# Holding back the last weight transfers of a streamed encoder block until the third transfer ahead has landed

## The chip, the cores and the metric

The kernel runs on all 8 cores of one Trainium2 chip. The metric is device time in microseconds (us) of the slowest core. Each core computes 128 of the 1024 rows of the sequence, and each core reads all of the weights for itself, so nothing is exchanged between cores.

## The reference, cut to what matters

```python
xn = rmsnorm(x, norm_mix_g)                      # x: 1024 x 1024 float32
proj = xn @ w_in                                 # 1024 x 2048: h, gate_b, gate_c, v
y_conv = gate_b * causal_conv3(gate_c * h)
y_pool = per group: (trailing mean(v) - v) @ pool_w, times pool_scale
x = x + concat(y_conv, y_pool) @ w_out           # 1024 x 1024
xn = rmsnorm(x, norm_mlp_g)
hid = square(relu(xn @ w_ff1))                   # 1024 x 4096
x = x + hid @ w_ff2                              # 4096 x 1024
return rmsnorm(x, norm_final_g)
```

All arithmetic is float32. The weights are by far the largest operand: some 46 MB, read once by each core.

## The kernel before, in words

**Blocks, pieces and transfers.** The weights are cut into 176 blocks of 128 rows by 512 columns (256 KB each) and stand in memory in the order in which TensorE uses them. A piece is 1, 2 or 4 neighbouring blocks that are split and multiplied together; there are 79 pieces, numbered from 0. A transfer is one DMA that brings one or more pieces to SBUF; there are 50 transfers, numbered from 0 to 49, all issued by SyncE (SP) in this order. Transfers 24 to 38 carry 4 blocks (1 MB) each. From block 156 on, where `BLOCKS - START[first] <= SHORT_TRANSFERS`, each piece is a transfer of its own: transfers 39 to 47 carry 2 blocks (512 KB, pieces 68 to 76) and transfers 48 and 49 carry 1 block (256 KB, pieces 77 and 78). These eleven transfers are the last 20 blocks.

**The ring of raw blocks.** A transfer writes to the tensor `raw`, a ring of 32 blocks (8 MB). Before it issues transfer t, SP waits until the blocks that lay in the same slots before have been used (`w_lo_ready`, the count of pieces that VectorE has finished), and until transfer t - 12 has been used, since the landing semaphores `raw_landed` are a ring of twelve (`LANDINGS`). Each of the sixteen DMA queues adds 1 to the semaphore when its share of the transfer is there; 16 means that all of it has landed. SP issues in order, so whatever stands behind a waiting transfer waits as well. After the last transfer SP has only the two last stores of the result to issue.

**The split.** Each piece passes two engines before TensorE uses it. ScalarE (ACT) waits for the transfer and writes the rounded high part `w_hi` (line 427); VectorE (DVE) waits for that and writes the rest, `w_lo = raw - w_hi` (line 544). Both go to rings of 20 blocks, and a slot of them comes free when TensorE has finished the piece in it (`piece_done`). Both engines also do the normalizations, the squared ReLU and the splitting of the activations between the pieces, in an order written out by hand.

**TensorE.** For each block it does three matmuls of 512 columns (line 804): high by high, low by high and high by low. The order of the pieces is in-projection, out-projection, and then the MLP in eight chunks of 512 hidden columns, where the first MLP matrix is three chunks ahead of the second at the end. Pieces 68 to 78 belong to the second MLP matrix (`ff2`). Pieces 72 and 73 and the last three, 76 to 78, are multiplied in halves of 256 columns (line 819, `quarter_pass`). The last three are interleaved by hand in `last_products`: eight matmuls of piece 76 and four of piece 77 need only `w_hi`; then four need `w_lo` of piece 76; then four need `w_hi` of piece 78, two `w_lo` of piece 77 and, as the very last, two `w_lo` of piece 78. Behind them follows the final normalization (lines 699 to 732) and the store.

Of the kernel before, what the change touches and what calls it, by code (L numbers as in the profile page):

```python
# [73 lines left out]
START = [sum(p.nk for p in PIECES[:n]) for n in range(len(PIECES) + 1)]  # L74
BLOCKS = START[-1]
# [17 lines left out]
def transfers():  # L93

    out = [range(n, n + 1) for n in range(V_END + 1)]
    out += [range(V_END + 1, V_END + 3), range(V_END + 3, H_END + 2)]
    first = H_END + 2
    while first < len(PIECES):
        size = 2 * TRANSFER_BLOCKS if START[first] in LONG_TRANSFERS else TRANSFER_BLOCKS
        if BLOCKS - START[first] <= SHORT_TRANSFERS:  # L100
            size = PIECES[first].nk
        end = first + 1
        while START[end] - START[first] < size:
            end += 1
        assert START[end] - START[first] == size
        out.append(range(first, end))
        first = end
    return out


TRANSFERS = transfers()
TRANSFER_OF = {n: t for t, group in enumerate(TRANSFERS) for n in group}

LAST_PIECES = range(FF2_END[CHUNKS - 1][0] + 1, len(PIECES))
# [14 lines left out]
LANDINGS = 12  # L129
# [37 lines left out]
def freed_by(n, ring):  # L167

    return sum(START[m] < START[n + 1] - ring for m in range(n))
# [6 lines left out]
def build(nc):  # L176
# [12 lines left out]
    with ExitStack() as ctx:  # L189
# [3 lines left out]
        def sem(name):  # L193
            return ctx.enter_context(nc.semaphore(name))
# [45 lines left out]
        raw_landed = [sem(f"raw_landed{s}") for s in range(LANDINGS)]  # L240
# [26 lines left out]
        def source(group):  # L267
            return weights[(START[group.start] - 1) * P * WIDE:(START[group.stop] - 1) * P * WIDE].rearrange("(p f) -> p f", p=P)

        def in_raw(first, stop):  # L270
            at = START[first] % RAW_BLOCKS
            return slice(at * WIDE, (at + START[stop] - START[first]) * WIDE)
# [62 lines left out]
        @block.sync  # L335
        def _(sp):
            def load(t):
                group = TRANSFERS[t]
                freed = freed_by(group.stop - 1, RAW_BLOCKS)
                if t >= LANDINGS:  # L340
                    freed = max(freed, TRANSFERS[t - LANDINGS].stop)
                if freed:
                    sp.wait_ge(w_lo_ready, freed)
                sp.dma_start(raw[:, in_raw(group.start, group.stop)], source(group)).then_inc(raw_landed[t % LANDINGS], 16)  # L344

            sp.dma_start(front_and_raw[:, REST:FRONT + WIDE], head_in).then_inc(raw_landed[0], 16)
            load(1)
            load(2)

            def load_x_t_rest(i):  # L350
                at = slice((REST_PARTS[i].start - PAIR) * T, (REST_PARTS[i].stop - PAIR) * T)
                sp.dma_start(front_and_raw[:, at], x_t_rest_in[:, at]).then_inc(x_t_rest_landed[i], 16)  # L352

            load_x_t_rest(0)
            load(3)
            load(4)
            load_x_t_rest(1)
            for t in range(V_HALF + 1, TRANSFER_OF[H_END + 1] + 1):
                load(t)
            sp.dma_start(pool_map_head[:, :], map_in).then_inc(pool_map_landed, 16)  # L360
            for t in range(TRANSFER_OF[H_END + 1] + 1, len(TRANSFERS)):
                load(t)
            for i, at in enumerate(QUARTERS):
                sp.wait_ge(scaled, i + 1)
                sp.dma_start(out[:, at], result[:, at]).then_inc(stored, 16)
            sp.wait_ge(stored, 16 * (1 + len(QUARTERS)))
# [50 lines left out]
        def _(act):  # L417
# [3 lines left out]
            def split_hi(n):  # L421
                t = TRANSFER_OF[n]
                if n == TRANSFERS[t].start:
                    act.wait_ge(raw_landed[t % LANDINGS], 16 * (t // LANDINGS + 1))
                if freed_by(n, SPLIT_BLOCKS):
                    act.wait_ge(piece_done, freed_by(n, SPLIT_BLOCKS))
                nc.scalar.activation(w_hi[:, in_split(n)], raw[:, in_raw(n, n + 1)], ACT.Copy).then_inc(w_hi_ready, 1)  # L427
# [611 lines left out]
```

## Time and profile before

| what | us |
|---|---|
| time before, median of 3 runs | 160.23 (160.19 to 160.67) |
| the profiled execution, its own time | 160.48 |
| span of its slowest core (core 5) | 158.6 |
| span of the eight cores | 157.4 to 158.6 |
| TensorE busy (matmuls) on core 5 | 148.9 |
| VectorE busy | 127.8 |
| ScalarE busy | 116.7 |
| GpSimd busy | 11.8 |

The time of an execution is made of the span of its slowest core and 1.9 us that lie outside the span (160.48 less 158.6). Rows of the trace count from the start of the span of core 5. A row of a timeline or of the chain can stand for several instructions in a row (x48). The granted TensorE clock was 0.986 to 0.995 of full speed over the eight cores.

### The profile page before, as it was taken

The page shows a single profiled execution, that of the slowest core. Times are in us where ns is not written, and L with a number is a line of the kernel's source. Part 1 is how long each engine was busy: PE and PEld are TensorE (multiplying, and loading weights), DVE is VectorE, ACT ScalarE, POOL GpSimd, SP SyncE. Part 2 cuts the span into 40 slices and gives each one's busy share as a digit, 9 for nine tenths or more (in the row PEclk, how much of TensorE's full clock was granted, in tenths as well). Part 3 has the DMA queues.
Part 4 walks back from the last instruction along what each step waited for, and adds up shares of the span by engine and source line. Part 5 has one row for each costly group of instructions (what it writes and reads, how often), then busy time and mean ns, then how long its engine had stood idle before and what let it go on. Part 6 is the DMA issues. An engine that isn't in the chain of part 4 may idle for free.

```text
span 158.6 us, 2607 instructions; the slowest of 8 cores (157.4 to 158.6 us)
## 1 busy us (share of the span) xinstructions
PE 148.9 (94%) x710; PEld 122.1 (77%) x710; DVE 127.8 (81%) x154; ACT 116.7 (74%) x151; POOL 11.8 (7%) x26
## 2 busy tenths in 40 slices
PE   6989989999999999999999999999999999999930
PEld 6758856888878888788888888888888888889820
DVE  0657476978888989999996996999896689999852
ACT  3377258699798929598789959797786899797331
POOL 4384006000000000000000000000000000000020
PEclk9999999999999999999999999999999999999997
DMA  5899999999999999999999999999999999992003
GB/s 145 222 301 333 328 319 352 345 347 329 353 333 341 351 355 331 351 351 331 335 312 353 333 331 314 327 353 314 351 335 331 353 354 329 333 343 101 0 0 132
DMA packets 8077, 47.77 MB, mean 301 GB/s; under 512 B 896, under 2 KB 1280, under 8 KB 3968
## 3 DMA queue, kind: packets, MB, share of 16 engines
q1 hardware_dynamic: 7920, 47.35, 89.0%
q10 hardware_dynamic: 144, 0.26, 0.4%
q8 instruction: 6, 0.10, 0.3%
q14 instruction: 7, 0.06, 0.1%
HBM read 47.09 MB, written 0.52 MB: 300 GB/s over the span
## 4 chain that ended last, share of the span: by engine, by line
PE 80%; DMA 9%; DVE 3%; SPq 3%; ACT 2%; issue 1%; DVEq 0%; ACTq 0%
PE bank L804 67%; DMA raw<-weights 9%; PE bank L819 3%; PE bank L861 3%; SPq L344 2%; PE bank L852 2%; PE bank L855 2%; ACT w_hi L427 1%; DVE x_rows L615 1%; DVE w_lo L544 1%; SPq L352 1%; PE bank L888 1%; PE bank L897 1%; PE bank L886 1%; PE bank L917 1%
## 5 line engine op out<-in xcount | busy, mean ns | idle before, releaser
L544 DVE TENSOR_TENSOR w_lo<-raw,w_hi 128x1024 fp32r<-128x1024 f32 (+2 forms) x79 | 103.1, 1344 | 17.2 <-ACT w_hi L427 16.4
L427 ACT ACTIVATE w_hi<-raw 128x1024 fp32r<-128x1024 f32 (+2 forms) x79 | 87.3, 1149 | 15.2 <-DMA raw<-weights 12.8
L804 PE MATMUL bank<-w_hi,xt_hi 128*128 128x512 f32 x104 | 32.9, 406 | 0.9 <-ACT w_hi L427 0.9
L804 PE MATMUL bank<-w_lo,xt_hi 128*128 128x512 f32 x104 | 31.9, 396 | 0.7 <-DVE w_lo L544 0.6
L804 PE MATMUL bank<-w_hi,xt_lo 128*128 128x512 f32 x104 | 31.3, 391 | 0.0
L804 PEld LDWEIGHTS bank<-w_lo,xt_hi 128*128 128x128 f32 x104 | 19.1, 188 | 6.8 <-issue 3.0
L804 PEld LDWEIGHTS bank<-w_hi,xt_lo 128*128 128x128 f32 x104 | 19.5, 188 | 4.3
L804 PEld LDWEIGHTS bank<-w_hi,xt_hi 128*128 128x128 f32 x104 | 18.6, 190 | 5.0 <-issue 1.9
L804 PE MATMUL bank<-w_lo,left_hi 128*128 128x512 f32 x64 | 19.4, 391 | 0.0
L804 PE MATMUL bank<-w_hi,left_hi 128*128 128x512 f32 x64 | 19.3, 392 | 0.0
L804 PE MATMUL bank<-w_hi,left_lo 128*128 128x512 f32 x64 | 19.2, 392 | 0.0
L804 PEld LDWEIGHTS bank<-w_hi,left_lo 128*128 128x128 f32 x64 | 11.9, 188 | 2.5
L804 PEld LDWEIGHTS bank<-w_lo,left_hi 128*128 128x128 f32 x64 | 11.9, 188 | 2.5
L804 PEld LDWEIGHTS bank<-w_hi,left_hi 128*128 128x128 f32 x64 | 11.9, 188 | 2.4
L413 POOL TENSOR_TENSOR mixer<-x_rows,mixer 128x512 f32<-128x512 f32 x1 | 1.3, 1292 | 122.5 <-DVE x_rows L699 122.5
L509 ACT ACTIVATE mixer<-bank 128x512 f32<-128x512 f32 x8 | 4.7, 593 | 5.0 <-PE bank L804 4.9
L852 PE MATMUL bank<-w_hi,halo_t 128*128 128x512 f32 x24 | 7.5, 394 | 0.0
L855 PE MATMUL bank<-w_lo,halo_t 128*128 128x512 f32 x24 | 7.4, 390 | 0.0
L867 PE MATMUL bank<-ones 128*128 128x128 f32 x20 | 4.6, 428 | 1.5 <-DVE ones L589 1.5
L512 ACT ACTIVATE hid<-mixer 128x512 f32<-128x512 f32 x8 | 5.1, 632 | 0.6
L867 PEld LDWEIGHTS bank<-ones 128*128 128x128 f32 x20 | 4.3, 331 | 1.4 <-issue 1.4
L852 PEld LDWEIGHTS bank<-w_hi,halo_t 128*128 128x128 f32 x24 | 4.5, 188 | 1.1
(105 smaller groups left out, 106.0 us busy)
## 6 DMA issues: line engine op xcount, KB each, us to landing
raw<-weights SPq DMA_DIRECT2D x27, 1024.0 KB, 19.6
raw<-weights SPq DMA_DIRECT2D x4, 2048.0 KB, 15.4
raw<-weights SPq DMA_DIRECT2D x12, 512.0 KB, 20.1
raw<-weights SPq DMA_DIRECT2D x1, 1536.0 KB, 17.4
raw<-weights SPq DMA_DIRECT2D x5, 256.0 KB, 7.6
raw<-head SPq DMA_DIRECT2D x1, 480.0 KB, 3.7
pool_map_head_sb<-pool_map_head SPq DMA_DIRECT2D x1, 320.0 KB, 17.6
raw<-x_t_rest SPq DMA_DIRECT2D x1, 256.0 KB, 8.4
```

The source lines that it names most:

```text
L344: sp.dma_start(raw[:, in_raw(group.start, group.stop)], source(group)).then_inc(raw_landed[t % LANDINGS], 16)
L352: sp.dma_start(front_and_raw[:, at], x_t_rest_in[:, at]).then_inc(x_t_rest_landed[i], 16)
L427: nc.scalar.activation(w_hi[:, in_split(n)], raw[:, in_raw(n, n + 1)], ACT.Copy).then_inc(w_hi_ready, 1)
L509: nc.scalar.activation(relu[c % 2], psum[BANK_FF1[c % 2]][:, :], ACT.Relu).then_inc(relu_ready, 1)
L512: nc.scalar.activation(hid[:, c % 2, :], relu[c % 2], ACT.Square).then_inc(hid_ready, 1)
L544: nc.vector.tensor_tensor(w_lo[:, in_split(n)], raw[:, in_raw(n, n + 1)], w_hi[:, in_split(n)].bitcast(F32), ALU.subtract).then_inc(w_lo_r ...
L804: done = nc.tensor.matmul(target(p), stationary, moving, start=first and i == 0, stop=last and i == 3 * p.nk - 1)
L819: done = nc.tensor.matmul(psum[BANK_LAST[q]][:, 0:QUARTER], block_of(p, kk)[activations == "lo"], (w_lo if weights == "lo" else w_hi)[:, a ...
L852: nc.tensor.matmul(psum[BANK_HALO[p.kind]][:, :], halo_t[:, p.k0 + kk, :], w_hi[:, split_block(n, kk)], start=first and kk == 0, stop=False)
L855: done = nc.tensor.matmul(psum[BANK_HALO[p.kind]][:, :], halo_t[:, p.k0 + kk, :], w_lo[:, split_block(n, kk)], start=False, stop=last and ...
L861: last = nc.tensor.transpose(psum[bank][:, j * T:(j + 1) * T], src[:, j * P:(j + 1) * P], ident[:, :])
L867: nc.tensor.matmul(psum[BANK_WARM][:, 0:P], ones[:, :], ones[:, :], start=True, stop=True)
```

## The change

SP gets one more wait ahead of each of the eleven transfers of the last 20 blocks: transfer t is issued only when all sixteen queues have landed transfer t - 3. Sizes, order, buffers and all other waits stay as they were, and no instruction of another engine changes.

```diff
+LEVEL_BLOCKS, LEVEL_WINDOW = 20, 3
...
                 if freed:
                     sp.wait_ge(w_lo_ready, freed)
+                if BLOCKS - START[group.start] <= LEVEL_BLOCKS:
+                    level = t - LEVEL_WINDOW
+                    sp.wait_ge(raw_landed[level % LANDINGS], 16 * (level // LANDINGS + 1))
                 sp.dma_start(raw[:, in_raw(group.start, group.stop)], source(group)).then_inc(raw_landed[t % LANDINGS], 16)
```

So transfer 39 waits for transfer 36, 40 for 37, and so on to 49, which waits for 46.

## Rows read from the trace of the kernel before

**Rows 1.** The page: its first line, TensorE's busy time, and GB/s in 40 slices.

```profile
span 158.6 us, 2607 instructions; the slowest of 8 cores (157.4 to 158.6 us)
PE 148.9 (94%) x710; PEld 122.1 (77%) x710; DVE 127.8 (81%) x154; ACT 116.7 (74%) x151; POOL 11.8 (7%) x26
GB/s 145 222 301 333 328 319 352 345 347 329 353 333 341 351 355 331 351 351 331 335 312 353 333 331 314 327 353 314 351 335 331 353 354 329 333 343 101 0 0 132
```

**Rows 2.** The chain that ended last, in order of time: start, duration, what.

```profile
5.78 13.75 DMA raw<-weights
...
24.98 0.70 PE bank L804 x2
...
112.03 10.92 PE bank L804 x48
...
136.62 6.85 PE bank L804 x30
143.47 2.87 PE bank L819 x24
146.35 2.75 PE bank L804 x12
149.09 2.65 PE bank L819 x22
...
151.83 0.49 DVE x_rows L704
```

**Rows 3.** Timeline of ScalarE, 142 to 148 us; in brackets its idle time before.

```profile
142.44 1.06 ACT L427 ACTIVATE w_hi<-raw 128x1024 fp32r<-128x1024 f32 x1 [0.33 <-DMA raw<-weights]
143.78 1.06 ACT L427 ACTIVATE w_hi<-raw 128x1024 fp32r<-128x1024 f32 x1 [0.28 <-DMA raw<-weights]
145.66 2.10 ACT L427 ACTIVATE w_hi<-raw 128x1024 fp32r<-128x1024 f32 x3 [0.82 <-DMA raw<-weights]
```

**Rows 4.** Timeline of VectorE, the splitting of pieces 72 to 78.

```profile
142.56 6.96 DVE L544 TENSOR_TENSOR w_lo<-raw,w_hi 128x1024 fp32r<-128x1024 f32 x7
```

**Rows 5.** Line 819 after 149.2 us: durations in ns, first and last start.

```profile
L819 PE MATMUL bank<-w_lo,xt_hi x8: 279/283/283, 150.4 to 151.7; 128*128 128x256 f32 x8
```

**Rows 6.** Transfers 36, 39, 46, 49 (line 344): issue duration ns, issued at, landing after.

```profile
L344 SPq DMA_DIRECT2D raw<-weights x1: 328/328/328, 106.1 to 106.1; - x1
DMA to landing us min/median/max: 19.1/19.1/19.1
...
L344 SPq DMA_DIRECT2D raw<-weights x1: 328/328/328, 113.0 to 113.0; - x1
DMA to landing us min/median/max: 20.2/20.2/20.2
...
L344 SPq DMA_DIRECT2D raw<-weights x1: 3388/3388/3388, 123.6 to 123.6; - x1
DMA to landing us min/median/max: 20.1/20.1/20.1
...
L344 SPq DMA_DIRECT2D raw<-weights x1: 328/328/328, 133.9 to 133.9; - x1
DMA to landing us min/median/max: 12.9/12.9/12.9
```

**Rows 7.** Line 344 over the whole span: landing times.

```profile
DMA to landing us min/median/max: 4.6/19.2/26.4
```

**Rows 8.** Windows of 1 us: engines' busy time, granted clock, DMA share, GB/s.

```profile
142.00:143.00 1.00, 1.00 (x6) 0.84 (x5) 1.00 (x2) 0.67 (x2) 0.00 (x0) 1.00 0.99 336
143.00:144.00 1.00, 1.00 (x9) 0.92 (x8) 1.00 (x2) 0.71 (x2) 0.00 (x0) 1.00 0.44 150
144.00:145.00 1.00, 1.00 (x11) 1.00 (x10) 1.00 (x2) 0.84 (x1) 0.00 (x0) 1.00 0.27 107
145.00:146.00 1.00, 1.00 (x11) 1.00 (x10) 1.00 (x2) 0.34 (x1) 0.00 (x0) 1.00 0.16 64
```

**Rows 9.** The page's DMA issues: KB each, us from issue to landing.

```profile
raw<-head SPq DMA_DIRECT2D x1, 480.0 KB, 3.7
out<-mixer SPq DMA_DIRECT2D x2, 128.0 KB, 2.3
```

## The prediction

> **What bounds the kernel now.** I read the page first, then the chain in order of time, then the timelines of ScalarE and VectorE at the end, and last each transfer of the weights by itself.
>
> The page shows TensorE busy for 148.9 of 158.6 us and the DMA stream at 310 to 355 GB/s until about 143 us [rows 1]. So there are two candidates, and the chain decides between them: it goes through a transfer only from 5.78 to 19.5 us, and from 24.98 us on through TensorE, until VectorE takes over at 151.83 [rows 2]. Is TensorE really at work there, or does a wait hide in "busy"? The rate answers this. 48 matmuls in 10.92 us are 0.228 us each, 30 in 6.85 us are 0.228, 12 in 2.75 us at the very end are 0.229 [rows 2]. The same rate where weights are plentiful and where they are scarce means that TensorE waits for nothing. If the 12 were held up at all, then by 12 x 0.001 us.
>
> The weights are nevertheless not far ahead at the end. ScalarE waits for a landing three times, 0.33, 0.28 and 0.82 us, before the pieces 74, 75 and 76 [rows 3]. Between these waits and TensorE lie two queues of finished work: VectorE works without a break on its last seven pieces, 142.56 to 149.52 [rows 4], and TensorE uses the low part of piece 76 first at 150.4 and that of piece 78 last at 151.7 [rows 5].
>
> **How late may a transfer land?** A last transfer of one block needs 0.6 us on ScalarE and 0.6 on VectorE (half of the 1.06 of a two-block piece, rounded up [rows 3], and of 1.17 [rows 4]; 7 instructions in 6.96 us are five of 1.17 and two of 0.6). Its low part is wanted by the last two matmuls, from 151.6 on [rows 5]. With 0.1 for handing over it may land at 151.6 - 1.3 = 150.3. It landed at 133.9 + 12.9 = 146.8 [rows 6]: a slack of 3.5 us. Transfer 47 (piece 76, two blocks) may land at 150.4 - 1.06 - 1.17 - 0.1 = 148.1; ScalarE took it at 145.66 when its wait ended [rows 3], so 145.6 at the latest: a slack of 2.5 us. The earlier pieces of the last 20 blocks lie behind busy stretches of ScalarE and VectorE as well, and I take 2.5 us for the tightest.
>
> **What the change adds.** Eleven waits on SP, no instruction on another engine. Behind a waiting SP stand only the next transfers and, from 155 us on, the stores, which come long after. So the whole effect is on when transfers 39 to 49 start.
>
> Transfer 39 was issued at 113.0 and will be issued when 36 has landed, at 106.1 + 19.1 = 125.2 [rows 6]: the wait binds, by 12 us. Transfer 49 moves from 133.9 to the landing of 46, 123.6 + 20.1 = 143.7, by 10 us [rows 6]. What covers this is the work still queued. Transfers 39 and 46 land at 133.2 and 143.7, seven transfers of 512 KB in 10.5 us, 1.5 us each [rows 6]. When t - 3 lands, t - 2 and t - 1 are still owed by the slowest queue, 3.0 us of work (more for 39 to 41, behind the 1 MB transfers). A transfer must bring its first data before that runs out.
>
> The latency of a transfer is not shown under such a load; the bounds are these. Below: the stores, 128 KB in 2.3 us, less 0.4 at 340 GB/s, 1.9 us; the first load, 480 KB in 3.7 us less 1.4, gives 2.3 us [rows 9]. Above: the shortest landing of any weights was 4.6 us [rows 7]; if its 256 KB took 0.8 us and all of the rest was latency, though it ran beside other early loads, that is 3.8 us. I take 2.3 us, since that row is a load with little in front of it and nothing else in it.
>
> With latency L a 512 KB transfer that finds the queues empty takes L + 1.5 us, and with 0.1 for the semaphore one round of three takes L + 1.6. The stream gives 3 x 1.5 = 4.5 us for it. At L = 2.3 a round needs 3.9: the slowest queue never runs dry, with 0.6 us to spare. Transfer 47 lands behind 46, at 143.7 + 1.5 = 145.2. Transfer 48 (256 KB, 0.8 us) lands at 146.0, and 49, issued at 143.8, lands at 143.8 + 2.3 + 0.8 = 146.9, against 146.8 before. At L = 3.8 each round is 0.9 late; two rounds lie between 40 and 46, so that 49 lands at 143.8 + 2 x 0.9 + 3.8 + 0.8 = 150.2, 3.4 us late. That is still inside its 3.5 us, and 47, with two such rounds, is 1.8 late, inside 2.5. So both ends of the latency give nothing on TensorE, the upper one with 0.1 us left.
>
> **What the change could give.** It stops quick queues from running ahead of laggards. That they do shows in the tail: 336 GB/s in the last full microsecond, then 150, 107 and 64 [rows 8]. These 321 KB, at 336 GB/s, would take 1.0 us, so that levelled queues could be done near 144 if the laggards can use the rate that the quick ones leave; the issue of 49 at 143.8 takes most of this back. ScalarE's three waits, 1.43 us together [rows 3], would shrink. None of it is on the chain: the slack behind them grows, and TensorE goes on at 0.228 us per matmul. The gain is 0. The blocked issue of transfer 46, 3.4 us [rows 6], goes too, and hides behind queued transfers now.
>
> **The sum.** Span 158.6, change 0, outside the span 1.9: 160.5 for an execution like the profiled one, which stood 0.25 over the median of the runs shown. Against the median: 160.2.
>
> **The rivals.**
>
> 1. *The window is too short and the queues run dry (slower).* One mechanism: under load a transfer takes longer to bring its first byte than the two ahead of it last. With delay 2(L - 2.9) for 46 and landing of 49 at 144.6 + 2(L - 2.9) + L, it decides from L = 3.8 us, where 49 passes 150.3. At twice the unloaded latency, L = 4.6, 49 lands at 152.6, TensorE ends 2.3 us later, and the time is 162.5. At L = 4.0 it lands at 150.8, 0.5 late: 160.7. For it: all 16 queues of 8 cores pull at once, and the depth of the stream falls from 20 us to 3. Against it: L must be 1.7 times what the first load shows. Chance of more than +0.5 us: 0.18.
> The Trainium skill, in DMA: Bandwidth & Descriptors, section Latency and other measured facts, speaks for this rival: it puts an HBM access at 0.2 us on average and 2 us at high load. Added to the 2.3 us here, an estimate from that page is L = 4.1 and a time of 161.0; no row here shows it.
>
> 2. *Levelling pays (faster).* Queues that end together bring the last pieces some 2 us sooner. It would give time only where TensorE waits for a split, and on core 5 it doesn't after 25 us; the most the rate leaves in the tail is under 0.1 us, so 160.1. More than 0.5 us, 159.7 or less, would need stalls that this profile does not have, on another core or in another execution. Chance 0.08.
>
> 3. *A queue changes its pace.* The slow queue is not always the same, and with a shallow window the hiccup of one holds all sixteen. Each such event costs the others at most the 1.5 us of a transfer. One fits in the 2.5 us; two in the last 10 us cost 0.5: 160.7. Chance 0.06, half of it over the limit.
>
> **How the numbers follow.** Forecast (no change) 0.68, rival 1 0.18, rival 2 0.08, rival 3 0.06. What a measurement of this kernel can tell from no change is about 0.3%, 0.5 us. Faster 0.08, same 0.71 (the forecast and half of rival 3), slower 0.21. The forecast's own range is 159.9 to 160.6, from the spread of the runs. The range for 8 in 10 goes up to L = 4.2 of rival 1, midway between the upper bound and twice the unloaded latency, 144.6 + 2.6 + 4.2 - 150.3 = 1.1 us, and down by the spread of the runs, 0.4: 159.8 to 161.3. Left out: longer rounds (about 0.11) and a true gain (0.07).
>
> **What would show it.** The issues of 39 to 49 must stand at 125 to 144 us, each just behind the landing of t - 3, with 3 to 5 us to landing in place of 13 to 21. The GB/s must stay near 335 until 143 and then fall steeply. TensorE's last matmul row must end near 151.7, at 0.12 us per half matmul, with no idle time on w_lo. The forecast is wrong if GB/s sags between 131 and 143 us, if 49 lands after 150.3, or if TensorE shows waits for L427 or L544 behind 144 us.

## The result and the profile after

The changed kernel takes 161.9 us (median of 5 runs, 161.52 to 162.68) against 160.23 us (160.12 to 160.67). The ratio on record is 1.0085, 95% interval 1.0056 to 1.0115: slower by 0.85%, some 1.4 us. (The two medians alone lie 1.67 us, 1.0%, apart.) I had forecast 160.2 us and no change, with a range up to 161.3. The profiled execution took 162.68 us; its slowest core was core 7.

The page of the changed kernel, its first line, TensorE's busy time and GB/s in 40 slices (4.02 us each), which answer to [rows 1]:

```profile
span 160.8 us, 2618 instructions; the slowest of 8 cores (157.0 to 160.8 us)
PE 150.1 (93%) x710; PEld 121.9 (76%) x710; DVE 128.3 (80%) x154; ACT 117.4 (73%) x151; POOL 11.1 (7%) x26
GB/s 87 255 300 330 325 322 353 349 336 351 336 340 326 361 344 334 330 351 330 302 314 342 340 338 349 336 342 342 342 351 336 325 232 255 238 256 271 80 0 130
```

From the 33rd slice on (129 us) the stream falls from some 340 to 232 to 271 GB/s. The chain in order of time (start, duration, what), where [rows 2] had nothing but TensorE:

```profile
111.86 20.31 DMA raw<-weights
...
132.24 4.89 DMA raw<-weights
...
137.21 6.74 DMA raw<-weights
...
144.02 5.17 DMA raw<-weights
```

The entries are transfers 38, 41, 44 and 47, each of the last three issued when the one before it in this list had landed. A round of three takes 4.9, 6.7 and 5.2 us; I had expected 4.5. The stream in windows (columns as in [rows 8]):

```profile
129.00:130.00 1.00, 1.00 (x6) 0.75 (x4) 1.00 (x2) 0.96 (x3) 0.00 (x0) 1.00 0.79 324
130.00:131.00 1.00, 1.00 (x9) 0.84 (x7) 1.00 (x1) 1.00 (x2) 0.00 (x0) 1.00 0.20 82
131.00:132.00 1.00, 1.00 (x7) 0.82 (x6) 0.82 (x2) 0.68 (x3) 0.00 (x0) 1.00 0.64 172
132.00:134.00 2.00, 2.00 (x10) 1.66 (x9) 1.96 (x3) 2.00 (x3) 0.00 (x0) 1.00 0.63 219
134.00:142.00 8.00, 8.00 (x38) 6.59 (x38) 7.43 (x8) 5.71 (x7) 0.00 (x0) 1.00 0.93 285
142.00:150.00 8.00, 7.71 (x44) 6.34 (x43) 6.07 (x6) 4.93 (x5) 0.00 (x0) 1.00 0.78 242
```

There is a hole at 130 us: the DMA engines are busy for a fifth of that microsecond. Transfer 38 counts as landed only at 132.2, and transfer 40, issued at 129.8, brings its first data at 131.5. So while the last queue still worked on 38, most of the others had nothing left. After the hole the stream doesn't come back to 336 GB/s. Transfers 47 and 49 land at 149.2 and 150.5; before, 47 landed at 145.5 and 49 at 146.8 [rows 6].

TensorE waits again. Four of its rows before (core 5): the last matmuls of piece 71, then the low part of piece 72, the high part of piece 76, and the last four of all.

```profile
142.86 0.61 PE L804 MATMUL bank<-w_lo,xt_hi 128*128 128x512 f32 x2
144.26 0.64 PE L819 MATMUL bank<-w_lo,xt_hi 128*128 128x256 f32 x4
148.93 0.64 PE L819 MATMUL bank<-w_hi,xt_hi 128*128 128x256 f32 x4
151.32 0.64 PE L819 MATMUL bank<-w_lo,xt_hi 128*128 128x256 f32 x4
```

The same four in the changed kernel (core 7), and behind them the third as core 6 shows it, whose span is 160.7 us:

```profile
143.38 0.61 PE L810 MATMUL bank<-w_lo,xt_hi 128*128 128x512 f32 x2
145.47 0.71 PE L825 MATMUL bank<-w_lo,xt_hi 128*128 128x256 f32 x4 [0.21 <-DVE w_lo L550]
150.52 0.71 PE L825 MATMUL bank<-w_hi,xt_hi 128*128 128x256 f32 x4
152.99 0.64 PE L825 MATMUL bank<-w_lo,xt_hi 128*128 128x256 f32 x4
...
150.38 0.71 PE L825 MATMUL bank<-w_hi,xt_hi 128*128 128x256 f32 x4 [0.89 <-ACT w_hi L433]
```

TensorE of core 7 is 0.52 us behind in the first of these rows, as it was at 120 us already, before any held transfer was needed. It is 1.21, 1.59 and 1.67 us behind in the others: 0.69 us are lost at piece 72 (transfer 43, which lands at 142.7 in place of 139.6) and 0.46 from there on, most of it at the high part of piece 76 (transfer 47).

The end of the changed kernel on ScalarE and VectorE:

```profile
149.32 2.10 ACT L433 ACTIVATE w_hi<-raw 128x1024 fp32r<-128x1024 f32 x3 [1.14 <-DMA raw<-weights]
153.79 0.63 ACT L531 ACTIVATE mixer<-x_rows 128x512 f32<-128x512 f32 x1 [2.37 <-DVE x_rows L705]
```

```profile
150.55 2.43 DVE L550 TENSOR_TENSOR w_lo<-raw,w_hi 128x1024 fp32r<-128x1024 f32 x3 [0.97 <-PE bank L810]
152.90 0.74 DVE L705 SCALAR_TENSOR_TENSOR x_rows<-bank,inv_mean,x_rows 128x512 f32<-128x512 f32 x1
153.56 0.87 DVE L710 SCALAR_TENSOR_TENSOR x_rows<-bank,inv_mean,x_rows 128x256 f32<-128x256 f32 x2
```

And the two of the kernel before that answer to lines 705 and 531:

```profile
149.44 0.74 DVE L699 SCALAR_TENSOR_TENSOR x_rows<-bank,inv_mean,x_rows 128x512 f32<-128x512 f32 x1
```

```profile
150.33 0.64 ACT L525 ACTIVATE mixer<-x_rows 128x512 f32<-128x512 f32 x1 [2.57 <-DVE x_rows L699]
```

In program order VectorE's addition of the first half of x (line 699 before, 705 now) stands behind the splits of all pieces. Before, it was done at 150.2, in the shadow of TensorE. Now it begins when the last split ends, at 152.9, and is done just when the quarter additions could begin (153.56, against 151.83 in [rows 2]). ScalarE's square of that half, hidden before, now stands in front of the square of a quarter. So the end is later by more than TensorE: VectorE's scaling of the last half starts at 156.97 in place of 154.88, 2.09 us, of which TensorE makes 1.67 and this order 0.42.

### The profile page after: what moved, and what is told of

Same layout as the page of the kernel before. It is cut to its first block, busy times and chain, and to the rows that moved or that the text cites. A ratio compares the mean times of both kernels' runs of the same rounds, so it can differ in the third digit from the quotient of the medians.

```text
span 160.8 us, 2618 instructions; the slowest of 8 cores (157.0 to 160.8 us)
## 1 busy us (share of the span) xinstructions
PE 150.1 (93%) x710; PEld 121.9 (76%) x710; DVE 128.3 (80%) x154; ACT 117.4 (73%) x151; POOL 11.1 (7%) x26
## 4 chain that ended last, share of the span: by engine, by line
PE 52%; DMA 32%; DVE 5%; ACT 3%; SPq 3%; issue 3%; DVEq 0%; ACTq 0%
PE bank L810 44%; DMA raw<-weights 32%; DVE w_lo L550 2%; ACT w_hi L433 2%; SPq L350 2%; PE bank L867 2%; PE bank L858 2%; PE bank L861 2%; DVE x_rows L621 1%; ACT mixer L531 1%; PE bank L894 1%; SPq L358 1%; PE bank L903 1%; PE bank L892 1%; PE bank L923 1%
## 5 line engine op out<-in xcount | busy, mean ns | idle before, releaser
L550 DVE TENSOR_TENSOR w_lo<-raw,w_hi 128x1024 fp32r<-128x1024 f32 (+2 forms) x79 | 103.7, 1347 | 19.8 <-ACT w_hi L433 17.6
```

The source lines that it names most:

```text
L550: nc.vector.tensor_tensor(w_lo[:, in_split(n)], raw[:, in_raw(n, n + 1)], w_hi[:, in_split(n)].bitcast(F32), ALU.subtract).then_inc(w_lo_r ...
```

## The experiments

All have eight cores and the whole computation. Ratios are to the kernel before, run beside them on the same chip (its medians there: 160.4 to 160.9 us). The question was why a round took 5.6 us on the mean in place of 4.5. At first two theories: A, a fixed latency near 4 us under load; B, the wait for the last of sixteen queues ties all to whichever is behind.

**Window 1.** `LEVEL_WINDOW = 1`.

> The window is 1 in place of 3: a transfer of the last 20 blocks is issued only when the one just ahead of it has landed, so nothing is queued in front of it, and the time from issue to landing is that of a transfer alone. Theory A (a fixed latency near 4 us under load, which makes a round of three 5.6 us in the changed kernel): a 512 KB transfer takes 5.5 us from issue to landing, eleven of them end some 35 us later than in the kernel before, about 195 us. Theory B (the latency is near 2.5 us as in the prediction; what lengthens the round is that the sixteen queues drift apart, and the wait is for the last of them): 3.8 to 4.2 us, because there is hardly anything to drift; eleven transfers end near 170, about 183 us.

Measured: 182.3 us, ratio 1.132 (1.128 to 1.137). Nine transfers of 512 KB on core 0, each alone:

```profile
L350 SPq DMA_DIRECT2D raw<-weights x9: 327/328/328, 131.6 to 161.8; - x9
DMA to landing us min/median/max: 3.4/3.6/4.2
```

Windows of 0.9 us around the one issued at 143.2:

```profile
143.20:144.10 0.90, 0.10 (x1) 0.00 (x0) 0.00 (x0) 0.83 (x1) 0.00 (x0) 0.50 0.00 0
144.10:145.00 0.90, 0.33 (x1) 0.36 (x2) 0.50 (x1) 0.23 (x1) 0.00 (x0) 0.50 0.68 114
145.00:145.90 0.90, 0.90 (x3) 0.71 (x3) 0.72 (x1) 0.00 (x0) 0.00 (x0) 0.50 0.93 369
145.90:146.80 0.90, 0.90 (x3) 0.71 (x3) 0.00 (x0) 0.00 (x0) 0.00 (x0) 0.50 0.25 100
```

A transfer alone takes 3.6 us, not 5.5. It brings nothing in the first 0.9 us after its issue, the next 0.9 us bring only 114 GB/s, and then it moves at 369. (TensorE, waiting most of the time, was granted half of its clock here, 1.2 GHz; it is off the question.) Theory A falls. Three transfers in a round could take 3.7 us, so latency alone doesn't explain 5.6.

**Window 6.** `LEVEL_WINDOW = 6`.

> The window is 6. Both theories: five transfers, 7.5 us of work, stand in front of each; TensorE waits for nothing again. 160.2 us, within 0.3% of the kernel before. If it is still slower by 0.5 us or more, it is not the depth of the queues but the late restart at transfer 39, and both theories miss.

Measured: ratio 0.9988 (0.9965 to 1.001), no change, as expected; 337 GB/s from 130 to 144 us on the slowest core.

**Hold once.** Only transfer 39 waits.

```diff
-                if BLOCKS - START[group.start] <= LEVEL_BLOCKS:
+                if BLOCKS - START[group.start] == LEVEL_BLOCKS:
```

> Only transfer 39 waits for the landing of transfer t - 3; 40 to 49 follow as in the kernel before. Theories A and B: 39 is issued near 125 us instead of 113, the queues still hold 2 MB then, and the ten behind it are issued at once as far as their slots are free, so nothing runs dry: 160.2 us, same as before. If the late restart itself is what costs, it is slower by 0.5 us or more.

Measured: 0.9991 (0.9971 to 1.0011). The late restart by itself costs nothing.

**Paced by TensorE.** No wait for a landing, nearly the same issue times (39 at 124.8, 41 at 132.5, 49 at 144.3 us on core 1). Each count is one higher than the expectation says.

```diff
-                    level = t - LEVEL_WINDOW
-                    sp.wait_ge(raw_landed[level % LANDINGS], 16 * (level // LANDINGS + 1))
+                    sp.wait_ge(piece_done, PACE[t - 39])   # 59, 62, 64, 65, ... 72
```

> The eleven transfers are issued at about the times at which the change should have issued them (125 to 144 us, 1.5 us apart), but SP waits for TensorE's count of finished pieces (58 for transfer 39, then 61, 63, 64 to 71) and not for a landing. The depth is that of window 3, the tie to the last of the sixteen queues is gone. Theory B (the tie costs: each round waits for whichever queue is last, and the others stand still meanwhile): GB/s stays above 310 from 131 to 143 us, the last landing is at 147 us, the time 160.2 to 160.7 us as before. Theory C (a queue that holds so little works slower, whoever releases it): GB/s sags to 240 to 280 as in the changed kernel, the last landing is after 149 us, 161.3 us or more.

Measured: 1.0097 (1.0061 to 1.0134), as slow as the change, though nothing waits for the last queue. A window of core 1:

```profile
132.00:134.00 2.00, 2.00 (x10) 1.54 (x9) 2.00 (x3) 2.00 (x4) 0.00 (x0) 1.00 0.32 111
```

So B isn't the cause either. The hole is there again, at 132 us. This gave theory D: the depth is counted from a landing, but most queues are far ahead of it.

**Windows 2 and 4.** `LEVEL_WINDOW = 2` and `= 4`.

> Window 2. With window 1 a 512 KB transfer alone took 3.5 us. If that were all, a round of two would take 3.6 us, 1.8 per transfer, and window 3 would lose nothing. Theory B: a round costs more than the lone transfer since it waits for the last of sixteen with another transfer among them: some 4.8 us a round, 2.4 per transfer, last landing near 155 us, 167 us in all. A pure latency (theory A in what is left of it): 1.8 per transfer, last landing near 150 us, 161.5 us.

> Window 4: three transfers, 4.5 us of work, stand in front of each. Theory B: the drift that a round of three could not cover, 1.1 us, is covered now: rounds of four take 6.0 to 6.4 us against 6.0 at full rate, the last landing comes before 148.5 us, 160.2 to 160.8 us. If the loss stays at 0.8% the depth is not what costs.

Measured: window 2 166.9 us, ratio 1.038 (1.034 to 1.043), last landing 155.4 us on core 5; window 4 0.9992 (0.9971 to 1.0013), last landing 147.9. Window 4 still loses a little, 285 GB/s from 132 to 138 us, inside the slack. The step from 3 to 4 is the whole loss. Both times met what B expected, but they are also what a depth counted from too late an event gives, so they don't tell B from D; the paced kernel does.

**Only the last five.** Window 3 for transfers 45 to 49 (`LEVEL_BLOCKS = 8`).

> Window 3 for the transfers of the last 8 blocks alone (45 to 49). Every theory in which a round of three takes 5.6 us in place of 4.5: one round and a bit, the last landing is 1 to 2 us late, inside the 3.5 us of slack, and the time is 160.2 us. If the loss is still 0.5 us or more, it is made at the last transfers and not summed over the rounds.

Measured: 1.0044 (1.002 to 1.0069), about half of the change's loss, where every theory so far said none. Part of that miss is the slack, which was smaller than I took it to be (below). The hole moves with the entrance (core 2):

```profile
138.00:140.00 2.00, 2.00 (x11) 1.65 (x10) 2.00 (x3) 1.57 (x3) 0.00 (x0) 1.00 0.36 82
```

**One wait alone, at transfer 41.**

```diff
-                if BLOCKS - START[group.start] <= LEVEL_BLOCKS:
+                if t == 41:
```

> Only transfer 41 waits, for the landing of transfer 38 (about 131.5 us); 39, 40 and 42 to 49 are issued as in the kernel before. This makes the state in which the changed kernel enters its window, two short transfers in front, once and never again. Theory D (when a landing is noticed, the sixteen queues are on the mean 3.6 us ahead of it; two transfers of 1.5 us in front do not bridge that, so most queues run dry once at 130 to 134 us, and a stream at full rate never regains it): the same hole of some 1.5 to 2 us in GB/s at 130 to 134 us, full rate after it, the last landing near 148.5 us and a time of 160.4 to 161.0. Theory R (each round costs by itself, the entrance nothing): no hole to speak of, 160.2.

Measured: 1.0096 (1.0071 to 1.0122). One single wait costs what the eleven cost, more than I expected of it. Core 6:

```profile
130.00:132.00 2.00, 2.00 (x10) 1.55 (x9) 1.39 (x2) 2.00 (x4) 0.00 (x0) 1.00 0.69 254
132.00:134.00 2.00, 1.89 (x9) 1.32 (x8) 2.00 (x3) 2.00 (x3) 0.00 (x0) 1.00 0.50 131
134.00:136.00 2.00, 2.00 (x13) 1.62 (x11) 2.00 (x3) 1.25 (x2) 0.00 (x0) 1.00 1.02 369
136.00:148.00 12.00, 11.02 (x61) 9.19 (x60) 9.68 (x10) 7.68 (x8) 0.00 (x0) 1.00 0.98 273
```

The hole of 130 to 134 us is there; against 336 GB/s it costs 0.5 + 1.2 = 1.7 us. Then, with all later transfers in the queues, the stream runs at 273 GB/s for 12 us while the engines count as 98% busy. That second part I had not expected. It isn't as strong on every core: with shares of 0.98 to 1.00 in the same window, core 7 has 285 GB/s and core 5 has 329.

**Paced sooner.** As the paced kernel, each release two pieces earlier (`PACE[t - 39] - 2`).

> As the paced kernel, but each transfer is released by TensorE two pieces (2.7 us) sooner. Theory D: with 1.5 us x 2 + 2.7 = 5.7 us in front, the lead of 3.6 us and the 0.9 us to first data are covered: GB/s stays above 320 from 130 to 143 us, 160.2 us as before. Theory C (pacing or gating as such makes the queues work slower): the loss of about 1% stays.

Measured: 0.9992 (0.9972 to 1.0012). The same way of gating, 2.7 us earlier, costs nothing. GB/s from 130 to 144 us was 305 on the slowest core and not above 320, so there the expectation missed (the other seven have 328 to 336); the last landing was still at 146.4 us. Theory C falls: it isn't the gate, it is how late it opens.

**Long transfers with and without the window.** `SHORT_TRANSFERS = 0`; five transfers of 1 MB in place of eleven. The control has `LEVEL_BLOCKS = 0`.

> The last 20 blocks go in five transfers of 1 MB in place of eleven short ones, with the window of 3 as in the change. Theory D: two transfers in front are now 6 us of work, more than 3.6 + 0.9, and nothing runs dry: within 0.2% of its own control without the window, though both may be slower than the kernel before by the coarser last landing (up to 0.5 us). Theory T (what counts is the number of transfers in the queues, not their time): the window costs 0.5 us or more here too.

> Control: the last 20 blocks in five transfers of 1 MB and no window at all. 160.2 to 160.8 us; all theories the same.

Measured: 1.0052 (1.0033 to 1.007) with the window, 1.0044 (1.0027 to 1.0062) without; 161.62 and 161.43 us. The window costs 0.1%, no more than the intervals. Three transfers in flight suffice when two of them are 6 us of work: what counts is time in the queues, not their number. (Coarser transfers cost 0.4% of their own. The last three pieces arrive together then, which probably is the reason.)

**Drained in the middle.** Transfer 30 waits once for transfer 29 (`if t == 30`, window 1).

> In the middle of the stream, where all transfers are of 1 MB, transfer 30 waits once until transfer 29 has landed, so that all queues are dry together near 105 us; 31 and all later ones are issued as in the kernel before, as deep as their slots allow. It asks why the stream stayed at 220 to 310 GB/s with busy queues after the hole in the kernel that holds transfer 41. Theory S (a stream that has run dry comes up slowly, whatever the transfers): GB/s after the restart is under 310 for 8 us or more. Theory G (it was the short transfers, crowded together): GB/s is back at 330 to 345 within 3 us of the restart. Either way the hole of 2 to 3 us isn't regained, and the time is 161.5 us or more.

Measured: 165.2 us, ratio 1.029 (1.024 to 1.033). Core 3; transfer 30 is issued at 104.1, just behind the landing of 29 at 104.0:

```profile
L350 SPq DMA_DIRECT2D raw<-weights x1: 328/328/328, 104.1 to 104.1; - x1
...
100.00:101.00 1.00, 1.00 (x6) 0.81 (x5) 1.00 (x2) 0.00 (x0) 0.00 (x0) 1.00 0.60 254
101.00:102.00 1.00, 1.00 (x6) 0.80 (x5) 1.00 (x2) 0.29 (x1) 0.00 (x0) 1.00 0.24 98
102.00:103.00 1.00, 1.00 (x6) 0.84 (x5) 0.78 (x2) 1.00 (x2) 0.00 (x0) 1.00 0.06 25
103.00:104.00 1.00, 1.00 (x7) 0.81 (x6) 1.00 (x1) 0.91 (x3) 0.00 (x0) 1.00 0.04 16
104.00:105.00 1.00, 1.00 (x6) 0.76 (x5) 0.38 (x2) 1.00 (x4) 0.00 (x0) 1.00 0.00 0
105.00:106.00 1.00, 1.00 (x6) 0.83 (x5) 0.68 (x2) 1.00 (x2) 0.00 (x0) 1.00 0.00 0
...
108.00:124.00 16.00, 13.71 (x57) 9.40 (x56) 10.27 (x10) 8.91 (x11) 0.00 (x0) 1.00 1.00 307
124.00:140.00 16.00, 15.43 (x68) 11.20 (x67) 13.32 (x13) 14.27 (x20) 0.00 (x0) 1.00 1.00 346
```

This is the reading that shows D directly. From 102 to 104 us the shares are 0.06 and 0.04, on the mean no more than one engine of sixteen, and its last data come at 103.7. The busy shares from 100 us on add up to 0.94 us, so the mean queue was done at 100.9, some 3.1 us before its transfer counted as landed. The first data of transfer 30 come at 106.2, 2.1 us behind its issue; on the eight cores it is 0.95 to 2.2 us.

And theory S holds over G: with transfers of 1 MB and full queues, the stream ran at 307 GB/s for 16 us after the restart, and at 346 only then. On the eight cores it is 305 to 320 from 108 to 124 us and 338 to 346 from 124 to 140; the kernel before has 332 to 342 from 108 to 124. (Five of the eight are under the 310 that the expectation named, or at it.)

## Why the prediction was wrong

**What bounds the kernel.** This held: in every kernel with the short transfers that kept its queues full the time was that of before, none came out faster (rival 2), and the wait did bind (39 issued at 126.3, 49 at 147.1 in place of the 143.8 forecast).

**The step that failed** is this one: "When t - 3 lands, t - 2 and t - 1 are still owed by the slowest queue, 3.0 us of work." True, and it says nothing of the other fifteen. A landing is counted when the last queue is through. At 143.7, when 46 landed [rows 6], 1 MB was owed by that count, 3.0 us; but by [rows 8] only some 216 KB were moved between then and 146.0, 0.6 us of work. The mean queue was 2.4 us ahead.

At the entrance it was more. The kernel before, from the landing of transfer 38 to the end of the stream, and the changed kernel (core 7), from the landing of 37, at which transfer 40 is issued:

```profile
131.49:147.00 15.51, 15.51 (x83) 13.30 (x82) 14.91 (x15) 13.05 (x15) 0.00 (x0) 1.00 0.79 265
...
129.73:150.50 20.77, 20.41 (x103) 16.42 (x102) 17.55 (x17) 15.09 (x18) 0.00 (x0) 1.00 0.77 239
```

At 131.49 the count owes 20 blocks, 5.24 MB, and 265 GB/s for 15.51 us are 4.11 MB: the mean queue is 1.13 MB, 3.4 us, ahead. At 129.73 the count owes 6.29 MB and 4.96 MB are still to be moved: 3.9 us ahead. Transfer 40 has 38 and 39 in front, 4.5 us by the count and 0.6 us for the mean queue, and its first data come 1.65 us after its issue. That is the hole at 130 us. Each transfer after it has only 3.0 us by the count in front. (The expectations say 3.6 us of lead, which I had read between two landings.) Worked out in the same way, the lead at the landing of 37 was 1.9 and 1.4 us on cores 4 and 5 of the changed kernel, which have the shortest spans, 157.0 and 158.1 us; it was 3.5 and 3.9 us on cores 6 and 7, which have the longest, 160.7 and 160.8.

I had the rows for this on the table and read from their tail only what levelling might give, not what it would take. The Trainium skill, DMA: Bandwidth & Descriptors, section Why a DMA increments its semaphore by 16 and not by 1, says that the engines of one transfer finish independently of each other; by that rule the trace agrees, as in the drained kernel one engine of sixteen works on alone for more than 1 us.

**"The slowest queue never runs dry, with 0.6 us to spare."** The latency of a lone transfer was near the prediction's: 3.6 us, 2.1 above its 1.5, where I took 2.3 for this. Whether it grows while other transfers are under way isn't settled; the first data took 1.65 and 2.1 us in the two cases above, against 0.9 to 1.5 in the kernel with window 1. The formula for a round, L + 1.6, left out the hole at the entrance, which is paid at once, and the slow recovery behind it. Rival 1 named the right place and the right symptom, a sag from 131 to 143 us, by the wrong mechanism, all queues short by the same latency; it had 0.18. All three signs of being wrong came: the sag, the last landing at 150.5, and TensorE's waits.

**"I take 2.5 us for the tightest"** was a term mis-sized. I followed the low parts to TensorE only, and on core 5 only, whose TensorE runs latest and so has room. The high part of piece 76 is wanted earlier, at 148.93 on core 5: transfer 47 may land at 148.93 - 1.06 - 0.1 = 147.8 there, a slack of 2.2 us. On core 1 of the kernel before, where 47 landed at 145.6, it is 1.1 us (147.83 - 1.06 - 0.1 - 145.6):

```profile
147.83 0.64 PE L819 MATMUL bank<-w_hi,xt_hi 128*128 128x256 f32 x4
```

On the eight cores it is 1.1 to 2.6 us, and in the changed kernel 47 landed as late as 149.2, against 145.5 on core 5 before. The earlier pieces had no number at all, and piece 72 cost core 7 0.69 us. Nor did I follow VectorE's addition of the first half of x and ScalarE's square of it, which cost the last 0.42 us there. They are not the cause of the loss: in the kernel that holds transfer 41 alone (core 6) and in the paced one (core 1), the same scaling starts 3.20 us behind TensorE's last matmul, as in the kernel before, and all of the loss is TensorE's.

**The parts of the loss.** One wait at the entrance makes all of it (ratio 1.0096 against 1.0085), the restart without a shallow window none (0.9991), the same depth without the tie to the last queue all of it (1.0097), one transfer more of depth none (0.9992). With the last five transfers alone half is lost; there are fewer microseconds left for the slow recovery, which may be why.

**Open.** Why a stream that has run dry works slower for ten microseconds and more, with engines that count as busy, wasn't settled, nor how the loss divides between the hole and this recovery. All eight cores run dry together here; no run has only one that does. Whether always the same queue is the laggard can't be read from this profile. A kernel that waits for the first of the sixteen queues in place of the last (`16 * (level // LANDINGS) + 1`) was written but gave no time.

## What to carry to other kernels

A wait on a transfer's full count measures the last queue, and the mean queue may be microseconds ahead, 1.4 to 3.9 here: a window of transfers in flight must cover that lead and the time to first data, counted in microseconds of work and not in transfers (here two transfers in front, 3.0 us, lost 0.85%, and three, 4.5 us, nothing). The lead can be read in the tail of any stream, as the bytes that the landings still owe less the bytes that are still moved. A stream at its full rate made no hole good in these runs, so a throttle that levels nothing on the chain is all risk. The slack of a late transfer must be worked out for every part that is wanted of it, here the high part before the low one, on every core and not only the slowest, and through everything that stands behind it in program order.

## What the runs showed of the hardware

- One transfer of 512 KB alone took 3.4 to 4.2 us from issue to landing, 0.9 us or more of them before any data (window 1).
- The count of all sixteen queues came 1.4 to 3.9 us behind the mean queue at the landing of transfer 37 in the changed kernel, by core; in the drained kernel one engine of sixteen was alone at work for more than 1 us, and on core 3 the count came 3.1 us behind the mean.
- After all queues had run dry, a full stream ran at 273 (short transfers, core 6) and 307 GB/s (1 MB, core 3) with busy shares of 0.98 and 1.00, for 12 and 16 us. With 1 MB transfers it was 305 to 320 GB/s on the eight cores, and 338 to 346 after that. The start of the changed kernel looks alike, 87, 255 and 300 GB/s in its first three slices and 330 in the fourth, though its first transfers are small as well.
